# A macaron encoder block on eight cores: a seventh weight slot in jobs one and two, and half of job two's residuals moved to job three's output steps

**Profiler page.** How to read it: one execution, slowest core, us unless ns; L and a number is a source line. 1 busy time by engine, 2 the same in 40 slices (tenths; PEclk the granted TensorE clock), 3 DMA queues, 4 the chain that set the end, 5 groups by cost and what they waited for, 6 DMA issues and landing times.

```text
span 2513.0 us, 41549 instructions; the slowest of 8 cores (2480.7 to 2513.0 us)
## 1 busy us (share of the span) xinstructions
PE 2438.2 (97%) x13057; PEld 1169.3 (47%) x13314; DVE 1389.2 (55%) x2535; ACT 926.5 (37%) x1649; POOL 206.2 (8%) x292
## 2 busy tenths in 40 slices
PE   4999999999899999999999999999999999999998
PEld 2444444444444444444444444444444444444444
DVE  5752446545278377287386386386486475434243
ACT  2311221222444545445445445444444434222221
POOL 1001100000010110111101100100101001000000
PEclk9999889999999999999999999999999999999999
DMA  9999768869799889889889756666655755865653
GB/s 264 231 254 242 221 144 223 228 169 302 217 235 247 226 208 254 231 199 268 227 207 257 218 188 209 210 194 211 217 200 189 228 166 176 278 216 189 218 192 122
DMA packets 136306, 545.20 MB, mean 217 GB/s; under 512 B 16416, under 2 KB 18720, under 8 KB 123552
## 3 DMA queue, kind: packets, MB, share of 16 engines
q1 hardware_dynamic: 120688, 440.20, 54.7%
q0 software_dynamic: 6192, 43.00, 12.7%
q10 hardware_dynamic: 9216, 59.33, 7.7%
HBM read 516.78 MB, written 94.37 MB: 243 GB/s over the span
## 4 chain that ended last, share of the span: by engine, by line
PE 87%; DMA 7%; DVE 2%; issue 2%; ACT 0%; SPq 0%; DVEq 0%; POOL 0%; ACTq 0%; POOLq 0%
PE psum_all L598 22%; PE psum_all L558 21%; PE psum_all L574 21%; PE psum_all L627 4%; PE psum_all L724 4%; PE psum_all L620 4%; DMA wf_s<-fw 3%; PE psum_all L636 2%; DMA fw<-w_ffn 2%; PE psum_all L504 2%; DMA stg<-w_cond 1%; PE psum_all L638 1%; DVE Sf L1291 1%; DMA fw<-wf_s 1%; PE psum_all L612 1%
## 5 line engine op out<-in xcount | busy, mean ns | idle before, releaser
L598 PE MATMUL psum_all<-fw,act 128*128 128x512 bf16 x2252 | 539.8, 387 | 17.0 <-DMA fw<-w_ffn 5.0
L558 PE MATMUL psum_all<-hF,fw 128*128 128x512 bf16 x2240 | 543.8, 384 | 4.3 <-issue 1.3
L574 PE MATMUL psum_all<-hF,fw 128*128 128x512 bf16 x2234 | 543.7, 384 | 3.8 <-issue 1.3
L906 ACT ACTIVATE tg<-psum_all 128x512 f32<-128x512 f32 x352 | 209.9, 596 | 712.6 <-PE psum_all L558 695.3
L1174 DVE SCALAR_TENSOR_TENSOR tg<-tg,psum_all 128x512 f32<-128x512 f32 x352 | 240.7, 684 | 288.4 <-ACT tg L906 285.7
L598 PEld LDWEIGHTS psum_all<-fw,act 128*128 128x128 bf16 x2288 | 222.4, 99 | 284.4 <-issue 67.9
L558 PEld LDWEIGHTS psum_all<-hF,fw 128*128 128x128 bf16 x2288 | 220.5, 99 | 261.0 <-issue 34.9
L574 PEld LDWEIGHTS psum_all<-hF,fw 128*128 128x128 bf16 x2288 | 220.0, 99 | 260.3 <-issue 33.1
L1180 DVE SCALAR_TENSOR_TENSOR act<-tg,psum_all 128x512 bf16<-128x512 f32 x352 | 241.0, 685 | 81.2 <-PE psum_all L574 75.2
L1191 DVE TENSOR_TENSOR ob<-psum_all,G 128x512 f32<-128x512 f32 x112 | 74.8, 686 | 144.0 <-ACT tg L913 143.1
L913 ACT ACTIVATE tg<-psum_all 128x512 f32<-128x512 f32 x128 | 75.8, 599 | 197.0 <-PE psum_all L598 180.2
(11 more groups left out here) (162 smaller groups left out, 2389.2 us busy)
## 6 DMA issues: line engine op xcount, KB each, us to landing
fw<-wf_s SPq DMA_DIRECT2D x320, 512.0 KB, 6.9
mw<-wm_s ACTq DMA_DIRECT2D x53, 1024.0 KB, 9.7
fwe<-wf_s SPq DMA_DIRECT2D x96, 512.0 KB, 4.4
stg<-w_cond SPq DMA_DIRECT2D x36, 1024.0 KB, 15.7
xre<-x SPq DMA_DIRECT2D x40, 512.0 KB, 12.4
wf_s<-w_ffn POOLq DMA_DIRECT2D x17, 1024.0 KB, 15.3
fw<-w_ffn POOLq DMA_DIRECT2D x32, 512.0 KB, 13.9
wf_s<-fw SPq DMA_DIRECT2D x32, 512.0 KB, 20.4
```

What stands on the lines that cost most here:

```text
L558: mt = P.matmul(bank(b), lhsT=w3[:, kk, 0:128], rhs=h[:, kk, :], start=(kk == 0), stop=(kk == 7))
L574: mt = P.matmul(bank(b + 1), lhsT=w3[:, kk, 128:256], rhs=h[:, kk, :], start=(kk == 0), stop=(kk == 7))
L598: mt = P.matmul(bank(tt), lhsT=acts[i][:, f, tt * 128:(tt + 1) * 128], rhs=wt[:, (f - f0) * 512:(f - f0 + 1) * 512], start=(f == 0), stop= ...
L906: A.activation(out=tg[(gi - 1) % 2][:], in_=bank(2 * (p % 2)), func=AF.Tanh, scale=0.5).then_inc(s_tanh, 1)
```

**Old kernel.**

| what | before |
|---|---|
| median of three runs | 2490.96 us |
| profiled execution: time, span of its slowest core (6) | 2514.03 us, 2513.0 us |
| spans of cores 0 to 5 in it | 2480.7 to 2485.0 us |
| granted clock, cores 0 to 5; 6 and 7 | 0.993 to 0.999; 0.986 |
| TensorE, VectorE, ScalarE, GpSimd busy | 97%, 55%, 37%, 8% |
| DMA share of core 4, 60 to 215, 215 to 305, 560 to 630, 630 to 720 us | 0.98, 0.92, 0.93, 0.86 |
| median from issue to landing: `fw<-w_ffn`, `wf_s<-fw`, `fw<-wf_s`, `xre<-x` | 13.9, 20.4, 6.9, 12.4 us |
| GpSimd's wait for the stores of `obb` before `vbe` is set | 33.6 us |

**Task.**

```python
# D_MODEL 1024, BATCH 8, SEQ 4096, D_FF 2816
mod = (silu(c) @ w_cond + b_cond)            # nine shifts, scales and gates
h = rmsnorm(x, pre0) * (1 + sc1) + sh1
gate, up = split(h @ w_in[0]); y = (silu(gate) * up) @ w_out[0]
x = x + 0.5 * gt1 * rmsnorm(y, post0)        # first FFN
h = rmsnorm(x, pre1) * (1 + sc2) + sh2
y = concat([window_attention(h), hgrn2(h)]) @ w_mix_out
x = x + gt2 * rmsnorm(y, post1)              # token mixer
h = rmsnorm(x, pre2) * (1 + sc3) + sh3
x = x + 0.5 * gt3 * rmsnorm(swiglu(h, 1), post2)   # second FFN
```

**Patch.** Jobs 0 and 1 use seven weight slots in the order of `RING7`; the seventh lies where a staging tile of the conditioning weights was. Job 1's eight residuals were all done in job 2's first half; now four are, and the second block's four follow at output steps 0, 2, 4 and 6 of job 2. Three memsets of GpSimd wait for less or are done later.

```diff
+RING7 = (3, 4, 6, 0, 1, 5, 2)
-RES_AT = {1: (1, 7, 12, 18), 2: (1, 4, 6, 9, 11, 14, 16, 19)}
+RES_AT = {_j: (1, 7, 12, 18) for _j in range(2, NJ)}
+RES_AT.update({0: (1, 4, 6, 9, 11, 14, 16, 19), 1: (1, 6, 11, 16)})
+RES_OUT = {0: 4, 2: 5, 4: 6, 6: 7}
         fw.append(at("fw5", [128, 2048], BF16, R + 45056))
+        fw.append(at("fw6", [128, 2048], BF16, R + 32768))
-                    slot = ("fw", p % (6 if j < 2 else 5))
+                    slot = ("fw", RING7[p % 7] if j < 2 else p % 5)
# VectorE, output steps
                     mods(j, "o", s)
+                    if j == 2 and s in RES_OUT:
+                        out_res(1, 1, RES_OUT[s] - 4)
# GpSimd: casts of job 0 (cast(f + 6) became cast(f + 7), likewise in the output steps)
-                if c < 6:
-                    k = (5, 6, 7, 7, 7, 7)[c]
+                if c < 7:
+                    k = (5, 6, 7, 7, 7, 7, 7)[c]
                     G_.wait_ge(d_stg[k].h, 16)
-                    if c == 5:
-                        G_.wait_ge(s_acc, 16)
+                    if c in (2, 5):
+                        G_.wait_ge(s_acc, {2: 8, 5: 16}[c])
                 else:
-                    free, value = released(0, c - 6)
+                    free, value = released(0, c - 7)
                     G_.wait_ge(free, value)
-                    G_.wait_ge(WB[c - 6][0], WB[c - 6][1])
+                    G_.wait_ge(WB[c - 7][0], WB[c - 7][1])
# GpSimd: memsets of job 2
-                    for s_ in (0, 1, 2, 3):
-                        G_.wait_ge(OB[1, 1, s_][1], OB[1, 1, s_][2])
                     for t in vbe:
                         G_.memset(t[:], 1.0)
-                    G_.memset(carry[:], 0.0)
                     G_.memset(PTs[:], 0.0).then_inc(s_zero, 1)
+                    if j == 2 and s == 11:
+                        for s_ in (2, 3):
+                            G_.wait_ge(OB[1, 1, s_][1], OB[1, 1, s_][2])
+                        G_.memset(carry[:], 0.0).then_inc(s_zero, 1)
# SyncE, job 2
+                        if j == 2 and f in (19, 21):
+                            load_res(1, {19: 4, 21: 5}[f])
+                    if j == 2 and k - 2 in RES_OUT:
+                        r = RES_OUT[k - 2]
+                        if r < 6:
+                            load_res(1, r + 2)
+                        store_res(1, r)
+                    if j == 2 and k in (7, 9):
+                        load_res(2, {7: 0, 9: 1}[k])
```

More of the change, by code:

```diff
@@ L236, in build @@
         d_wm = {g: sem("cast_wm" + g) for g in MG}
-        d_fw = [Land(sem("fw%d" % i)) for i in range(6)]
-        d_fp = [Land(sem("fp%d" % i)) for i in range(6)]
-        d_wb = [Land(sem("wb%d" % i)) for i in range(6)]
+        d_fw = [Land(sem("fw%d" % i)) for i in range(7)]
+        d_fp = [Land(sem("fp%d" % i)) for i in range(7)]
+        d_wb = [Land(sem("wb%d" % i)) for i in range(7)]
         d_stg = [Land(sem("stg%d" % i)) for i in range(8)]
@@ L383, in build @@
             d_stg[c].next()
-        WB = {c: d_wb[c % 6].next() for c in range(NCHUNK)}
+        WB = {c: d_wb[c % 7].next() for c in range(NCHUNK)}
         mod_land = {}
@@ L933, in before @@
                         T = T0 + t
+                        if T == 0:
+                            A.wait_ge(s_zero, 1)
                         A.wait_ge(s_qk, T + 1)
@@ L969, in before @@
                     if t is not None:
+                        if T0 + t == 0:
+                            A.wait_ge(s_zero, 2)
                         A.wait_ge(s_kT, T0 + t + 1)
@@ L977, in before @@
                         else:
-                            A.wait_ge(s_zero, 1)
+                            A.wait_ge(s_zero, 2)
                         A.activation(out=Sb[:, 0, :], in_=carry[:, t, :], func=AF.Copy).then_inc(s_sb, 1)
@@ L1241, in attn_norm @@
                     V.wait_ge(X2S[T - 4][0], X2S[T - 4][1])
+                if T == 0:
+                    V.wait_ge(OB[1, 1, 0][1], OB[1, 1, 0][2])
                 V.wait_ge(s_at, T + 1)
@@ L1282, in state @@
                 else:
-                    V.wait_ge(s_zero, 1)
+                    V.wait_ge(s_zero, 2)
+                    V.wait_ge(OB[1, 1, 1][1], OB[1, 1, 1][2])
                 for n in range(8):
@@ L1470, in residuals @@
             def residuals(j, f):
-                if j and f in RES_AT[NBK[j - 1]]:
-                    k = RES_AT[NBK[j - 1]].index(f)
+                if j and f in RES_AT[j - 1]:
+                    k = RES_AT[j - 1].index(f)
                     out_res(j - 1, k // 4, k % 4)
@@ L1641, in pool @@
                 x_root(0, tt)
-            for c in range(6):
+            for c in range(7):
                 cast(c)
@@ L1666, in pool @@
                     roots(j, 2 * f + 1)
-                    if j == 0 and f + 6 < NCHUNK:
-                        cast(f + 6)
+                    if j == 0 and f + 7 < NCHUNK:
+                        cast(f + 7)
                     if (j, f) in MIX_CASTS:
@@ L1703, in pool @@
                         cast_second()
-                    if j == 0 and i == 1 and NF + 6 * nn + ci + 6 < NCHUNK:
-                        cast(NF + 6 * nn + ci + 6)
+                    if j == 2 and s == 11:
+                        for s_ in (2, 3):
+                            G_.wait_ge(OB[1, 1, s_][1], OB[1, 1, s_][2])
+                        G_.memset(carry[:], 0.0).then_inc(s_zero, 1)
+                    if j == 0 and i == 1 and NF + 6 * nn + ci + 7 < NCHUNK:
+                        cast(NF + 6 * nn + ci + 7)
         def sp():
@@ L1841, in sp @@
                     if j:
-                        ats = RES_AT[NBK[j - 1]]
-                        for k in range(2, 4 * NBK[j - 1]):
+                        ats = RES_AT[j - 1]
+                        for k in range(2, len(ats)):
                             if ats[k - 2] == f - 2:
                                 load_res(j - 1, k)
-                        for k in range(4 * NBK[j - 1]):
+                        if j == 2 and f in (19, 21):
+                            load_res(1, {19: 4, 21: 5}[f])
+                        for k in range(len(ats)):
                             if ats[k] == f - 2:
@@ L1891, in sp @@
                         load_res(j, k)
-                    if (k in (6, 8) and j < LAST) or (j == LAST and k in (4, 5)):
+                    if j == 2 and k - 2 in RES_OUT:
[5 more added lines that the diff above has]
+                        load_res(2, {7: 0, 9: 1}[k])
+                    elif (k in (6, 8) and 2 != j < LAST) or (j == LAST and k in (4, 5)):
                         load_res(j, {6: 0, 8: 1, 4: 0, 5: 1}[k])
```

**Outcome.** New time over old: 1.0015, so close to no change.

| what | before | after |
|---|---|---|
| median of 21 runs each | 2490.11 us | 2495.39 us |
| ratio of undisturbed runs, 95% interval | | 1.0015 (1.0008 to 1.0022) |
| fastest and slowest core of the profiled execution | 2480.7, 2513.0 us (core 6, granted clock 0.986) | 2473.1, 2495.0 us (clock 0.996 on both) |
| cores 0 to 5 of it | 2480.7 to 2485.0 us | 2473.1 to 2495.0 us |

Some runs of every kernel here had one die at a lower clock; all ratios leave them out while the medians do not, and the changed kernel's undisturbed runs alone have a median of 2493.17 us, inside the predicted 2476 to 2495 us. The kernel became 0.15% slower, and it did so in a peculiar way: its fastest core is 7.6 us faster than the fastest one before, while its cores lie 22 us apart, where cores 0 to 5 lay 4.3 us apart before.

The account below looks back on a forecast made before the run. TensorE is busy for 97% of the span, so only its idle time and clock can be won. Gains of 4 + 2.5 + 0.5 = 7 us, less 0.5 us for new contention, gave 2484.5 us, range 2476 to 2495 us.

Parts of the forecast that it names:

- The seventh slot: First job: a seventh weight slot gives margin, so the 5.0 us wait for an FP32 weight chunk should go; counted 4 us.
- The moved residuals: Third job: 4 MB of residual transfers leave the crowded first half for the output steps; 2 to 3 us of 4.5 us.
- The last 0.5 us of that sum: Stretches with the weight waits: fewer holes may lift the clock from 0.98, worth under 1 us, summed as 0.5 us.
- The 0.5 us taken off for new contention: Deduction from the summed gain of 7 us for new contention, with no place or transfer named; 0.5 us.
- The way named for a slower kernel, 2498 us: Third job's output steps: residuals 6 and 7 load late, VectorE stalls, TensorE waits 3 to 5 us twice; about 2498 us.

**Why the prediction was wrong.**

**The seventh slot, said to end the wait for an FP32 weight chunk at the end of job 0 and to be worth 4 us: right, a little small.** With the slot alone the kernel took 2483.06 us, 0.21% less (0.11 to 0.31), about 5 us, and that wait (for `w_ffn`), 2.4 to 5.0 us on the eight cores before, fell to at most 0.7 us.

**The moved residuals, said to be worth 2 to 3 us at the weight waits of job 2: right for that place, not for the kernel's time.** These waits went from 2.9 to 6.1 us a core to 1.0 to 3.9 us. The forecast had 4 MB leave job 2's gate chunks; it was 3 MB, as the loads of the second block's first two residuals stay there, at chunks 19 and 21. With both gains the fastest core ended at 2473.1 us in place of 2480.7, a gain of 7.6 us where the sum had 7 us. The last 0.5 us of that sum, for a clock back at full speed in this stretch, can't be told apart: on core 4 the granted clock from 560 to 630 us did go from 0.98 to 1.00. In the kernel's time the residuals' share never showed: with the late tile described below mended, the whole change took 2482.70 us, and the seventh slot alone 2483.06 us.

**The 0.5 us taken off for new contention: this is the step that failed.** Nothing was said of where these 0.5 us come from or which transfer would be late. What the second block's residuals add to job 2's output steps is 3 MB of transfers (two loads of x, four stores of 512 KB each), in a stretch that had been quieter: from 630 to 645 us the DMA share of cores 0 to 5 was 0.36 to 0.55, and is 0.73 to 1.05 with the change. Right behind come two casts of GpSimd's queue. Their packets take a DMA engine 3.0 us on average, those of SyncE's queue 0.20 us. The Trainium skill, "DMA: Bandwidth & Descriptors", section "Queues, rings and completion order", says that each DMA engine takes turns between its queues by whole packets; by that rule the queue with small packets starves while a cast runs. The trace agrees: in 8 us of a cast on core 0 SyncE's queue started 16 packets, one for each of the 16 DMA engines, against 470 in the 9 us before. The first tile of x for the mixer's next norm is issued some 9 us into job 3. Before, it found SyncE's queue empty (7 packets in 1.5 us on core 0); now the backlog was still there, the tile went in at its end, on four cores it was caught by a third cast (half of the mixer's output weights, issued by GpSimd behind job 3's third gate chunk), and it landed after up to 24.7 us in place of 6.0; ScalarE and VectorE, which work in order, stood in front of it for 14.8 and 13.5 us, and TensorE for 11.2 us.

**The main cause** of the 0.15% loss is therefore this late x tile at the start of job 3, caused by the moved residual transfers together with the two casts in front of it: either alone leaves the tile on time. Four runs show it: with the seventh slot alone, the casts in their place and no residual transfers before them, there is no such wait and 2483.06 us; with the residual move alone (and GpSimd's memsets as changed) there is one of 10.1 us on the slowest core and 2495.67 us; and with the whole change, but the tile issued 23 to 32 us earlier, there is none and the kernel takes 2482.70 us. With the whole change and the two casts moved out of the stretch the tile landed within 6.3 us too, but TensorE then waited up to 6.1 us for job 3's weights, among whose loads the casts now ran, and the time was 2491.27 us.

**The price of the wait was missed as well.** The forecast summed a typical core. The kernel's time is that of the slowest of eight cores, and the new wait struck four of them in the profiled run, whose cores were 22 us apart; that no run took under 2490.34 us fits a wait in every one. Core 0 left 11.2 us idle, and its clock was at 1.2 GHz for the matmuls behind it, where it had been full before TensorE stopped. The Trainium skill, "TensorE: Matmul & The Clock Gate", part 1, has it that "the default state is throttled, and activity releases the throttle"; the granted clock of 1.00, 0.72, 0.50, 0.50 and 0.92 in five stretches of 5 us agrees.

**The way named for a slower kernel, 2498 us, had the right kind and the wrong place.** It had VectorE wait for residuals 6 and 7 in the output steps and TensorE at the PSUM banks. VectorE did wait for a residual's load: 2.9 to 4.6 us on the eight cores, but for residual 5, which was not named. For residual 6 it waited 0.6 to 1.6 us on six cores, for residual 7 not at all, and TensorE's waits for the freed banks there stayed at 0.5 us or less each. What cost time was not the lateness for their own users but that for the next one in the queue. The 2495.39 us lie just above the range of 2476 to 2495 us.

Not tried: the loads and the stores of the residuals apart, the memsets apart, and the third cast moved. Which of the transfers weighs more in the backlog stays open.

**What to carry to other kernels.**

A transfer that is moved out of a crowded stretch is paid for by whatever stands behind it in the same queue; ask which load comes next there, how long before its use it is issued, and which engine that works in order would stop for it. Here 6 us from issue to landing had looked like a property of the load, and it was one of an empty queue. With eight cores judge a change by its slowest core: a gain of 7 us on the fastest core is lost if a wait of 11 us strikes another.

**What the runs showed of the hardware.**

Packets of the casting queue took 3.0 us on average (4.5 us for one of 32 KB), those of SyncE's queue 0.20 us, in the same 50 us. In 8 us of a cast SyncE's queue started 16 packets, against 470 in the 9 us before. With the casts in the stretch a 512 KB load took up to 24.7 us to land (29.0 us when issued into the middle of it); with the casts moved away, and the same residual transfers ahead of it, 4.1 to 6.3 us.
